# Opening of a two-layer decoder trunk: weights requested beside the tokens, taps loaded in three parts, later token tiles split straight from PSUM

## The chip, the core and the metric

The kernel runs on one core of a Trainium2 chip. The metric is device time of one execution in microseconds; lower is better. The kernel before takes 1495.84 us (median of three runs, 1494.45 to 1497.25).

## What is computed

One inference step of a two-layer trunk on 336 tokens (16 meta, 256 prompt, 64 sample tokens) of width 1024. Each layer has two token mixers beside each other and a channel mixer: a dense SwiGLU in layer 0, top-2-of-8 experts in layer 1. The change touches only what stands ahead of the first projection, and that projection's inputs:

```python
hn = _rmsnorm(h, norm1_g[l])
u = hn @ w_in[l]
pool_out, pool_buf = _pool_mixer(pool_pasts[l], u[..., :POOL_WIDTH], ...)
conv_out, conv_buf = _conv_module(conv_pasts[l], u[..., POOL_WIDTH:], conv_dw_w[l], ...)
h = h + jnp.concatenate([pool_out, conv_out], axis=-1) @ w_out[l]
```

`conv_dw_w` holds the taps: 31 rows of 512 channels for each of the two layers.

## The kernel before

Activations are kept transposed: channels on partitions, 336 tokens along the free axis, so `h` is eight tiles (k = 0 to 7) of 128 x 336. Every product is made in three matmuls, high x high, low x high and high x low (`mm3`, L1674 to L1676): ScalarE (ACT) makes the high part of an operand by a copy that rounds, VectorE (DVE) the low part by a subtraction. Weights come in slots of 128 x 2048 numbers (1 MB). SyncE (SP) asks for slot n into one of six buffers `raw`, ACT makes `w_hi`, DVE makes `w_lo`, in program order; semaphores tie them together. There is no scheduler: the order on each engine is the order of the code.

The opening, in the order of the work:

- **SP** asks for the tokens in five pieces into `x_tok` (L530): meta, three of the prompt, the sample. The first three count on `x_first`, the last two on `x_landed`. It then waits for `x_first`, asks for slot 0 in two halves of 512 KB (L563, L564), waits until the first half is in, and only then asks for slots 1, 2 and 4 (L567); slots 3 and 5 need no load. The next slot waits for DVE to be done with slot 0.
- **ACT's queue** asks for six small parameter vectors (`par_rows`, L863) and, in one transfer, for the taps (`dw_rows`, 31 partitions of two rows of 2 KB, L865).
- **TensorE (PE)** runs `keep_busy` matmuls of 128 columns that nobody reads (12 calls, L1711; a call shows as two records), waits for all tokens, turns them by 24 transposes into eight PSUM banks (L1724; the parameters are turned after k = 3, L1721), and runs 10 more `keep_busy` calls. A bank of a later k is reused when an earlier tile has been copied out (`evac`).
- **DVE** copies k = 0 to 3 from PSUM to `h` (L1183) and the parameters (L1185), makes `w_lo` of slot 0's first half (L1188), then `x_lo` of k = 0 to 3 (L1176), `w_lo` of the second half (L1193), `x_lo` of k = 4 to 7, and `w_lo` of slot 1 (L497).
- **ACT** makes `w_hi` of the first half (L979), copies k = 4 to 7 from PSUM to `h` (L983), makes `x_hi` of k = 0 to 3 from `h` (L872), `w_hi` of the second half (L986), `x_hi` of k = 4 to 7, `w_hi` of slot 1 (L488), squares the tokens for the norm (L882, summed along the way), and goes on to slot 2.
- **PE** then runs slot 0: 24 matmuls for k = 0 to 3 as soon as the first half and each `x_lo` are there, 24 for k = 4 to 7, then turns the taps (L1789), runs slot 1 (48 matmuls), spreads the norm's factors (L1706) and turns the past states, which GpSimd (POOL) asks for once the second half of slot 0 has landed (L671).

Of the kernel before, what the change touches and what calls it, by code (L numbers as in the profile page):

```python
# [6 lines left out]
F32 = mybir.dt.float32  # L7
# [3 lines left out]
ALU = mybir.AluOpType  # L11
ACT = mybir.ActivationFunctionType
# [4 lines left out]
MM_BANKS = 6  # L17
# [6 lines left out]
def hybrid_trunk(nc, x_prompt, x_sample, state_pool, state_conv, meta_tokens, norm1_g, w_in, pool_w,  # L24
# [15 lines left out]
    KD = D // P  # L40
    TP = META + SEQ
    T = TP + DB * DS
# [20 lines left out]
    TAPW = NB * STEPS  # L63
    ZERO = P - BLK
    VAR_AT = ((0, 1, 2), (1, 1, 5))
    WARM = (12, 10)

    W_AT, D_AT = (0, 1, 2, 4, 6, 9), (3, 5, 7, 8)
    S_POOL_W, S_PW, S_OUT = 10, 11, 12
# [5 lines left out]
    MIX_BASE = [0, DOWN_BASE + sum(len(x) for x in DOWN_PARTS)]  # L75
# [22 lines left out]
    GROUP = {}  # L98
# [32 lines left out]
    with ExitStack() as ctx:  # L131
# [10 lines left out]
        h = sb("h", [P, KD, T])  # L142
# [13 lines left out]
        NG1, NG2, PSC, DWB, LNG, LNB = (0, KD), (16, KD), (32, NG), (40, KC), (48, KC), (56, KC)  # L156

        def col(l, which, k):
            c = which[0] + l * which[1] + k
            return params[:, c:c + 1]  # L160
# [9 lines left out]
        x_hi = sb("x_hi", [P, KD, T], F32R, dense)  # L170
# [352 lines left out]
        def _(sp):  # L523
# [23 lines left out]
            for n, (src, nk, ncol) in enumerate(SLOTS):  # L547
                if is_diag(n):

                    continue  # L550
                if n - W_AT[5] in MIX_BASE:
                    for half in (0, 1):
                        turn_tiles(MIX_BASE.index(n - W_AT[5]), half)
                if n >= RAW:
                    reuse(n)
                    if is_diag(n - RAW):
                        _, l, c = SLOTS[n - RAW][0]
                        sp.wait_ge(mm_done, GROUP[("conv", l, c)] + 1)
                dst = raw[:, n % RAW, 0:nk * ncol].rearrange("p (k n) -> p k n", k=nk)
                if n == 0:  # L560

                    sp.wait_ge(x_first, 16 * (len(PIECES) - 2))
                    sp.dma_start(dst[:, 0:nk // 2], src[:, 0:nk // 2]).then_inc(half_landed, 16)  # L563
                    sp.dma_start(dst[:, nk // 2:nk], src[:, nk // 2:nk]).then_inc(landed[0], 16)  # L564
                    sp.wait_ge(half_landed, 16)
                    continue
                sp.dma_start(dst, src).then_inc(landed[n % RAW], 16)  # L567
                if FFN_BASE + RAW <= n <= FFN_BASE + RAW + CHUNKS:
                    c = n - FFN_BASE - RAW
                    for dst in ([xg_chunks[c]] if c < CHUNKS else []) + [obuf_chunks[c]]:  # L570
                        sp.dma_start(dst.rearrange("p (k n) -> p k n", k=KD),
                                     ones[:].unsqueeze(1).broadcast_to([P, KD, P])).then_inc(filled, 16)
# [283 lines left out]
        def _(act):  # L856
# [4 lines left out]
            for (at, n), w in ((NG1, norm1_g), (NG2, norm2_g), (PSC, pool_scale), (DWB, conv_dw_b),  # L861
                               (LNG, conv_ln_g), (LNB, conv_ln_b)):
                act.dma_start(par_rows[at:at + L * n, :], w.rearrange("l (k p) -> (l k) p", p=P)  # L863
                              ).then_inc(par_landed, 16)
            act.dma_start(dw_rows[:], conv_dw_w.rearrange("l t c -> t l c")).then_inc(taps_landed, 16)  # L865

            def x_hi_parts(i, l, which, ks=range(KD)):
                for k in ks:
                    if k == 0:
                        act.wait_ge(evac, max(h_group(i, 0), GROUP[("params",)] + 1))  # L870
                    act.wait_ge(evac, h_group(i, k))
                    nc.scalar.activation(x_hi[:, k, :], h[:, k, :], ACT.Copy, scale=col(l, which, k)  # L872
                                         ).then_inc(x_hi_done, 1)
# [103 lines left out]
            half = SLOT // 2  # L977
            act.wait_ge(half_landed, 16)
            nc.scalar.activation(w_hi[:, 0, 0:half], raw[:, 0, 0:half], ACT.Copy).then_inc(half_hi_done, 1)  # L979
            for k in range(KD // 2, KD):  # L980
                act.wait_ge(evac, GROUP[("x", k)])
                act.wait_ge(mm_done, GROUP[("x", k)] + 1)
                nc.scalar.activation(h[:, k, :], ps[:, GROUP[("x", k)] % MM_BANKS, 0:T], ACT.Copy).then_inc(evac, 1)  # L983
            x_hi_parts(0, 0, NG1, range(KD // 2))
            act.wait_ge(landed[0], 16)
            nc.scalar.activation(w_hi[:, 0, half:SLOT], raw[:, 0, half:SLOT], ACT.Copy).then_inc(hi_done, 1)  # L986
            split_at[0] = 1
            x_hi_parts(0, 0, NG1, range(KD // 2, KD))
            mixer_layer(0)


# [132 lines left out]
        def _(dve):  # L1124
# [48 lines left out]
            def x_lo_parts(i, l, which, ks=range(KD)):  # L1173
                for k in ks:
                    dve.wait_ge(x_hi_done, KD * i + k + 1)
                    nc.vector.scalar_tensor_tensor(x_lo[:, k, :], h[:, k, :], col(l, which, k),  # L1176
                                                   x_hi[:, k, :].bitcast(F32), ALU.mult, ALU.subtract
                                                   ).then_inc(x_lo_done, 1)


            for k in range(KD // 2):
                made(("x", k))
                nc.vector.tensor_copy(h[:, k, :], bank(("x", k))[:, 0:T]).then_inc(evac, 1)  # L1183
            made(("params",))
# [3 lines left out]
            nc.vector.tensor_tensor(w_lo[:, 0, 0:half], raw[:, 0, 0:half], w_hi[:, 0, 0:half].bitcast(F32), ALU.subtract  # L1188
                                    ).then_inc(half_lo_done, 1)
            dve.wait_ge(evac, GROUP[("params",)] + 1)  # L1190
            x_lo_parts(0, 0, NG1, range(KD // 2))
            dve.wait_ge(hi_done, 1)
            nc.vector.tensor_tensor(w_lo[:, 0, half:SLOT], raw[:, 0, half:SLOT], w_hi[:, 0, half:SLOT].bitcast(F32),  # L1193
                                    ALU.subtract).then_inc(lo_done, 1)
            split_at[0] = 1
            dve.wait_ge(evac, GROUP[("x", KD - 1)] + 1)
            x_lo_parts(0, 0, NG1, range(KD // 2, KD))

            def copy_states(l):
                for i, (_, rows) in enumerate(state_dsts(l)):  # L1200
# [460 lines left out]
        def _(pe):  # L1661
            def bank(name):
                return ps[:, GROUP[name] % MM_BANKS, :]
# [96 lines left out]
            def mixer_layer(l):  # L1760
# [9 lines left out]
                if l == 0:  # L1770
                    outs = [group(("win", 0, 2 * WIN_ORDER[0] + i)) for i in (0, 1)]
                    hi, lo = dense_slot(0, 256)
                    for q in (0, 1):
                        if q:
                            split_ready(0)
                        else:
                            pe.wait_ge(half_lo_done, 1)
                        for i in (0, 1):
                            cols = slice(P * i, P * (i + 1))
                            for k in range(q * KD // 2, (q + 1) * KD // 2):  # L1780
                                pe.wait_ge(x_lo_done, k + 1)
                                ins = mm3(outs[i][:, 0:T], hi[:, k, cols], lo[:, k, cols], x_hi[:, k, :], x_lo[:, k, :],
                                          k == 0, k == KD - 1)
                            if q:
                                ins.then_inc(mm_done, 1)

                    pe.wait_ge(taps_landed, 16)
                    for o in range(L * KC):
                        ins = nc.tensor.transpose(TAP_BANK[:, TAPS * o:TAPS * (o + 1)],  # L1789
                                                  dw_rows[:, o // KC, P * (o % KC):P * (o % KC + 1)],  # L1790
                                                  ident[0:TAPS, 0:TAPS])
                    ins.then_inc(taps_turned, 1)
                else:
                    w_in_slot(0)
                    token_sums(("norm", 2 * l), sqs, sq_ready, 2 * l)
# [349 lines left out]
```

## Time and profile before

| | us |
|---|---|
| median of three runs | 1495.84 |
| lowest, highest | 1494.45, 1497.25 |
| span of the profiled execution | 1493.8 |
| first matmul of slot 0 in the profiled execution | 19.74 |
| first matmul of slot 1 | 27.92 |

The profile lists each engine's instructions with start and duration, counted from the first instruction. The span is 2.0 us below the median of the runs; the runs also count what lies around it.

### The profile page before, as it was taken

How to read it: one execution, taken by the hardware profiler on the slowest of the kernel's cores; microseconds unless marked ns; L12 is line 12 of the kernel's file. 1: busy time of each engine (PE TensorE's matmuls, PEld its weight loads, DVE VectorE, ACT ScalarE, POOL GpSimd, SP SyncE). 2: the span in 40 equal slices, each digit the busy share in tenths (PEclk: the TensorE clock that was granted, in tenths of full speed). 3: DMA queues.
4: the chain of work that ended last, by engine and by line, in shares of the span. 5: the costliest groups of instructions: out<-in, count | busy, mean ns of one | idle time of the engine just before them, and what ended most of it. 6: DMA issues, size and time to landing. Idle time of an engine off the chain costs nothing.

```text
span 1493.8 us, 21275 instructions
## 1 busy us (share of the span) xinstructions
PE 1461.5 (98%) x7895; PEld 1263.8 (85%) x7895; DVE 1182.0 (79%) x976; ACT 915.1 (61%) x740; POOL 202.1 (14%) x224
## 2 busy tenths in 40 slices
PE   8999999999999999999999999999999999999995
PEld 7879999999979977888888888888888888888884
DVE  4888655544686688888888888888888888888887
ACT  4253433333224587777777777777777777777773
POOL 1465000002344047500000000000000000000002
PEclk9999999999999999999999999999999999999997
DMA  7556996353284399999999999999999999999993
GB/s 203 159 188 207 334 286 198 95 173 113 64 253 161 119 364 400 384 395 377 390 364 385 386 361 384 379 379 382 374 382 371 376 385 361 382 388 370 382 379 113
DMA packets 249680, 453.56 MB, mean 304 GB/s; under 512 B 9605, under 2 KB 99781, under 8 KB 249631
## 3 DMA queue, kind: packets, MB, share of 16 engines
q1 hardware_dynamic: 245056, 442.33, 83.4%
q0 software_dynamic: 2960, 9.73, 2.0%
q10 hardware_dynamic: 1615, 0.85, 0.2%
q8 instruction: 30, 0.49, 0.1%
q14 instruction: 19, 0.16, 0.0%
HBM read 426.51 MB, written 26.37 MB: 303 GB/s over the span
## 4 chain that ended last, share of the span: by engine, by line
PE 66%; DVE 2%; ACT 1%; issue 1%; DVEq 0%; ACTq 0%
PE ps L1676 21%; PE ps L1674 21%; PE ps L1675 21%; PE ps L2044 2%; ACT w_hi L512 0%; PE ps L2034 0%; PE ps L2023 0%; DVE w_lo L517 0%; PE ps L1921 0%; PE ps L1757 0%; DVE yt L1656 0%; PE ps L2112 0%; DVE w_lo L1312 0%; PE ps L2113 0%; PE ps L1872 0%
## 5 line engine op out<-in xcount | busy, mean ns | idle before, releaser
L517 DVE TENSOR_TENSOR w_lo<-raw,w_hi 128x2048 fp32r<-128x2048 f32 x336 | 764.5, 2290 | 117.6 <-ACT w_hi L512 116.3
L512 ACT ACTIVATE w_hi<-raw 128x2048 fp32r<-128x2048 f32 x334 | 639.5, 1915 | 123.4 <-PE ps L1676 122.2
L1676 PE MATMUL ps<-w_hi,xg_lo 128*128 128x512 f32 x896 | 351.4, 392 | 0.0
L1674 PE MATMUL ps<-w_hi,xg_hi 128*128 128x512 f32 x896 | 350.9, 392 | 0.0
L1675 PE MATMUL ps<-w_lo,xg_hi 128*128 128x512 f32 x896 | 350.7, 391 | 0.0
L1675 PEld LDWEIGHTS ps<-w_lo,xg_hi 128*128 128x128 f32 x896 | 168.3, 188 | 37.2
L1674 PEld LDWEIGHTS ps<-w_hi,xg_hi 128*128 128x128 f32 x896 | 168.3, 188 | 36.7 <-DVE w_lo L517 0.2
L1676 PEld LDWEIGHTS ps<-w_hi,xg_lo 128*128 128x128 f32 x896 | 168.3, 188 | 36.1
L1674 PE MATMUL ps<-x_hi,w_hi 128*128 128x336 f32 x580 | 186.3, 321 | 5.9 <-DVE x_lo L1176 2.5
L1675 PE MATMUL ps<-x_lo,w_hi 128*128 128x336 f32 x580 | 183.6, 317 | 0.0
L1676 PE MATMUL ps<-x_hi,w_lo 128*128 128x336 f32 x580 | 182.9, 315 | 0.0
L1674 PE MATMUL ps<-w_hi,ft_hi 128*128 128x512 f32 x448 | 180.4, 403 | 0.4 <-DVE w_lo L517 0.4
L1676 PE MATMUL ps<-w_hi,ft_lo 128*128 128x512 f32 x448 | 176.0, 393 | 0.0
L1675 PE MATMUL ps<-w_lo,ft_hi 128*128 128x512 f32 x448 | 175.4, 392 | 0.0
L497 DVE TENSOR_TENSOR w_lo<-raw,w_hi 128x2048 fp32r<-128x2048 f32 (+3 forms) x39 | 83.9, 2150 | 56.0 <-ACT w_hi L488 54.2
L801 POOL DMA_INDIRECT og<-obuf,out_row_i x6 | 10.2, 1706 | 830.3 <-SPq L619 828.8
L488 ACT ACTIVATE w_hi<-raw 128x2048 fp32r<-128x2048 f32 (+3 forms) x41 | 70.2, 1723 | 76.9 <-PE ps L1676 69.3
L1674 PEld LDWEIGHTS ps<-x_hi,w_hi 128*128 128x128 f32 x580 | 109.0, 188 | 9.7 <-issue 5.7
L1675 PEld LDWEIGHTS ps<-x_lo,w_hi 128*128 128x128 f32 x580 | 108.9, 188 | 0.4
L1676 PEld LDWEIGHTS ps<-x_hi,w_lo 128*128 128x128 f32 x580 | 108.7, 187 | 0.0
L1676 PEld LDWEIGHTS ps<-w_hi,ft_lo 128*128 128x128 f32 x448 | 84.1, 188 | 18.6
L1674 PEld LDWEIGHTS ps<-w_hi,ft_hi 128*128 128x128 f32 x448 | 84.2, 188 | 17.4 <-DVE w_lo L517 1.2
(283 smaller groups left out, 1576.1 us busy)
## 6 DMA issues: line engine op xcount, KB each, us to landing
raw<-in_moe_w_gate_dram SPq DMA_DIRECT2D x112, 1024.0 KB, 7.2
raw<-in_moe_w_up_dram SPq DMA_DIRECT2D x112, 1024.0 KB, 7.4
raw<-in_moe_w_down_dram SPq DMA_DIRECT2D x112, 1024.0 KB, 7.3
raw<-in_w_in_dram SPq DMA_DIRECT2D x11, 1024.0 KB, 5.2
raw<-in_ffn_w_gate_dram SPq DMA_DIRECT2D x11, 1024.0 KB, 6.0
raw<-in_ffn_w_up_dram SPq DMA_DIRECT2D x11, 1024.0 KB, 6.4
raw<-in_w_out_dram SPq DMA_DIRECT2D x8, 1024.0 KB, 7.7
obuf<-ones SPq DMA_DIRECT2D x15, 512.0 KB, 7.9
```

The source lines that it names most:

```text
L488: nc.scalar.activation(hi, r, ACT.Copy).then_inc(hi_done, 1)
L497: nc.vector.tensor_tensor(lo, r, hi.bitcast(F32), ALU.subtract).then_inc(lo_done, 1)
L512: nc.scalar.activation(hi, r, ACT.Copy).then_inc(hi_done, 1)
L517: nc.vector.tensor_tensor(lo, r, hi.bitcast(F32), ALU.subtract).then_inc(lo_done, 1)
L801: nc.gpsimd.indirect_dma_start(out=og[:, i, t, :], out_offset=None, in_=obuf, in_offset=bass.IndirectOffsetOnAxis(ap=out_row_i[:, i, t:t + ...
L1674: nc.tensor.matmul(out, a_hi, b_hi, start=start, stop=False)
L1675: nc.tensor.matmul(out, a_hi, b_lo, start=False, stop=False)
L1676: return nc.tensor.matmul(out, a_lo, b_hi, start=False, stop=stop)
L2044: ins = nc.tensor.transpose(T_[:, P * k:P * (k + 1)], act_f[:, P * k:P * (k + 1)], ident[:])
```

## The change

- SP no longer waits: it asks for both halves of slot 0 and for slots 1, 2 and 4 right behind the tokens.
- The taps are loaded in three parts, of rows 0 to 15, 16 to 29, and row 30; PE waits for all three.
- `keep_busy` runs 24 calls ahead of the tokens and 6 behind the transposes (before: 12 and 10).
- For k = 4 to 7 ACT makes `x_hi` and DVE `x_lo` from the PSUM bank, not from `h`; the copies into `h` come after them and after `w_hi` of slot 1. The second half of slot 0 is made after k = 5.

```diff
-    WARM = (12, 10)
+    WARM = (24, 6)
+    TAP_LOADS = ((0, 16), (16, 30), (30, 31))
+    EARLY = KD // 2
@@ SP
                 if n == 0:
-                    sp.wait_ge(x_first, 16 * (len(PIECES) - 2))
                     sp.dma_start(dst[:, 0:nk // 2], src[:, 0:nk // 2]).then_inc(half_landed, 16)
                     sp.dma_start(dst[:, nk // 2:nk], src[:, nk // 2:nk]).then_inc(landed[0], 16)
-                    sp.wait_ge(half_landed, 16)
                     continue
@@ ACT
-            act.dma_start(dw_rows[:], conv_dw_w.rearrange("l t c -> t l c")).then_inc(taps_landed, 16)
+            for t0, t1 in TAP_LOADS:
+                act.dma_start(dw_rows[t0:t1], conv_dw_w[:, t0:t1, :].rearrange("l t c -> t l c")
+                              ).then_inc(taps_landed, 16)
...
-            for k in range(KD // 2, KD):
-                act.wait_ge(evac, GROUP[("x", k)])
-                act.wait_ge(mm_done, GROUP[("x", k)] + 1)
-                nc.scalar.activation(h[:, k, :], ps[:, GROUP[("x", k)] % MM_BANKS, 0:T], ACT.Copy).then_inc(evac, 1)
-            x_hi_parts(0, 0, NG1, range(KD // 2))
+            x_hi_parts(0, 0, NG1, range(EARLY))
+            def x_hi_banks(ks):
+                for k in ks:
+                    act.wait_ge(mm_done, GROUP[("x", k)] + 1)
+                    nc.scalar.activation(x_hi[:, k, :], ps[:, GROUP[("x", k)] % MM_BANKS, 0:T], ACT.Copy,
+                                         scale=col(0, NG1, k)).then_inc(x_hi_done, 1)
+            x_hi_banks(range(EARLY, EARLY + 2))
             act.wait_ge(landed[0], 16)
...
-            x_hi_parts(0, 0, NG1, range(KD // 2, KD))
+            x_hi_banks(range(EARLY + 2, KD))
+            split_to(MIX_BASE[0] + W_AT[1])
+            for k in range(EARLY, KD):
+                act.wait_ge(evac, GROUP[("x", k)])
+                act.wait_ge(x_lo_done, k + 1)
+                nc.scalar.activation(h[:, k, :], ps[:, GROUP[("x", k)] % MM_BANKS, 0:T], ACT.Copy).then_inc(evac, 1)
@@ DVE
+            def x_lo_banks(ks):
+                for k in ks:
+                    dve.wait_ge(x_hi_done, k + 1)
+                    nc.vector.scalar_tensor_tensor(x_lo[:, k, :], bank(("x", k))[:, 0:T], col(0, NG1, k),
+                                                   x_hi[:, k, :].bitcast(F32), ALU.mult, ALU.subtract
+                                                   ).then_inc(x_lo_done, 1)
+            x_lo_banks(range(EARLY, EARLY + 2))
             dve.wait_ge(hi_done, 1)
...
-            dve.wait_ge(evac, GROUP[("x", KD - 1)] + 1)
-            x_lo_parts(0, 0, NG1, range(KD // 2, KD))
+            x_lo_banks(range(EARLY + 2, KD))
@@ PE
-                    pe.wait_ge(taps_landed, 16)
+                    pe.wait_ge(taps_landed, 16 * len(TAP_LOADS))
```

SP's queue after the tokens, before:

```order
L530 DMA x_tok<-in_x_sample_dram 64x1024
L563 DMA raw<-in_w_in_dram 128x4x256 [waits x_first]
L564 DMA raw<-in_w_in_dram 128x4x256
L567 DMA raw<-in_w_in_dram 128x8x256 [waits half_landed]
L567 DMA raw<-in_w_in_dram 128x8x256 x2
L567 DMA raw<-in_w_in_dram 128x8x256 [waits lo_done]
```

and in the changed kernel:

```order
L532 DMA x_tok<-in_x_sample_dram 64x1024
L564 DMA raw<-in_w_in_dram 128x4x256
L565 DMA raw<-in_w_in_dram 128x4x256
L567 DMA raw<-in_w_in_dram 128x8x256 x3
L567 DMA raw<-in_w_in_dram 128x8x256 [waits lo_done]
```

No request has moved; the two waits are gone, and the first that is left is the one for the buffer of slot 0.

ACT from the taps' load to the token squares, before:

```order
L865 DMA dw_rows<-in_conv_dw_w_dram 31x2x512
L979 ACT_TABLE_LOAD
L979 ACTIVATE w_hi<-raw 128x1024 [waits half_landed]
L983 ACTIVATE h<-ps 128x336 [waits mm_done,evac] x4
L872 ACTIVATE x_hi<-h,params 128x336 [waits evac] x4
L986 ACTIVATE w_hi<-raw 128x1024 [waits landed0]
L872 ACTIVATE x_hi<-h,params 128x336 [waits evac] x4
L488 ACTIVATE w_hi<-raw 128x2048 [waits landed1]
L882 ACTIVATE y,nt<-x_tok 112x1024
```

and in the changed kernel:

```order
L866 DMA dw_rows<-in_conv_dw_w_dram 16x2x512
L866 DMA dw_rows<-in_conv_dw_w_dram 14x2x512
L866 DMA dw_rows<-in_conv_dw_w_dram 1x2x512
L981 ACT_TABLE_LOAD
L981 ACTIVATE w_hi<-raw 128x1024 [waits half_landed]
L874 ACTIVATE x_hi<-h,params 128x336 [waits evac] x4
L988 ACTIVATE x_hi<-ps,params 128x336 [waits mm_done] x2
L993 ACTIVATE w_hi<-raw 128x1024 [waits landed0]
L988 ACTIVATE x_hi<-ps,params 128x336 [waits mm_done] x2
L490 ACTIVATE w_hi<-raw 128x2048 [waits landed1]
L1000 ACTIVATE h<-ps 128x336 [waits x_lo_done,evac] x4
L884 ACTIVATE y,nt<-x_tok 112x1024
```

The four copies into `h` have moved from ahead of the first `x_hi` to behind `w_hi` of slot 1, and two `x_hi` have moved ahead of slot 0's second half.

DVE from the first half of slot 0 to slot 1, one piece of the difference:

```order
 SCALAR_TENSOR_TENSOR x_lo<-h,params,x_hi 128x336 [waits x_hi_done] x3
+SCALAR_TENSOR_TENSOR x_lo<-ps,params,x_hi 128x336 [waits x_hi_done] x2
 TENSOR_TENSOR w_lo<-raw,w_hi 128x1024 [waits hi_done]
-SCALAR_TENSOR_TENSOR x_lo<-h,params,x_hi 128x336 [waits x_hi_done,evac]
-SCALAR_TENSOR_TENSOR x_lo<-h,params,x_hi 128x336 [waits x_hi_done] x3
+SCALAR_TENSOR_TENSOR x_lo<-ps,params,x_hi 128x336 [waits x_hi_done] x2
```

Two `x_lo` have moved ahead of `w_lo` of the second half, and none waits for a copy into `h` any more.

## Rows read from the trace of the kernel before

**Rows 1.** Two stages: us, busy us (records) of PE, PEld, DVE, ACT, POOL; clock, DMA, GB/s
```profile
20.00:62.00 42.00, 41.56 (x345) 38.26 (x348) 31.66 (x49) 17.66 (x25) 11.88 (x6) 1.00 0.56 145
...
520.00:1470.00 950.00, 948.19 (x4283) 777.75 (x4282) 835.71 (x487) 714.18 (x484) 76.21 (x59) 1.00 1.01 375
```

**Rows 2.** PE in order of time: start, us, line, operation [idle before <- releaser]
```profile
1.88 4.67 PE L1711 MATMUL ps<-ones,ident 128*128 128x128 f32 x24 [1.88 <-POOLq L640]
8.96 2.47 PE L1724 MATMUL ps<-ident,x_tok 112*128 112x112 f32 x12 [2.40 <-DMA x_tok<-in_x_sample_dram]
...
19.74 0.39 PE L1674 MATMUL ps<-x_hi,w_hi 128*128 128x336 f32 x1 [2.52 <-DVE x_lo L1176]
...
27.92 0.42 PE L1674 MATMUL ps<-x_hi,w_hi 128*128 128x336 f32 x1
...
35.41 0.73 PE L1706 MATMUL ps<-scratch,ones 112*128 112x336 f32 x2
```

**Rows 3.** ACT in order of time, opening
```profile
15.61 1.06 ACT L979 ACTIVATE w_hi<-raw 128x1024 fp32r<-128x1024 f32 x1 [10.44 <-DMA raw<-in_w_in_dram]
16.57 1.88 ACT L983 ACTIVATE h<-ps 128x336 f32<-128x336 f32 x4
18.35 1.96 ACT L872 ACTIVATE x_hi<-h,params 128x336 fp32r<-128x336 f32 x4
...
23.03 1.91 ACT L488 ACTIVATE w_hi<-raw 128x2048 fp32r<-128x2048 f32 x1
24.84 1.05 ACT L882 ACTIVATE y<-x_tok 112x1024 f32<-112x1024 f32 x1
...
27.86 0.19 ACT L882 ACTIVATION_READ_ACCUMULATOR scratch<-x_tok 112x1 f32 x1
```

**Rows 4.** DVE in order of time, opening
```profile
9.78 2.19 DVE L1183 COPY h<-ps 128x336 f32<-128x336 f32 x4 [9.78 <-PE ps L1724]
11.89 0.21 DVE L1185 COPY params<-ps 128x64 f32<-128x64 f32 x1
16.70 1.23 DVE L1188 TENSOR_TENSOR w_lo<-raw,w_hi 128x1024 fp32r<-128x1024 f32 x1 [4.59 <-ACT w_hi L979]
19.03 2.01 DVE L1176 SCALAR_TENSOR_TENSOR x_lo<-h,params,x_hi 128x336 fp32r<-128x336 f32 x4 [1.10 <-ACT x_hi L872]
...
24.97 2.29 DVE L497 TENSOR_TENSOR w_lo<-raw,w_hi 128x2048 fp32r<-128x2048 f32 x1 [0.53 <-ACT w_hi L488]
...
30.83 0.51 DVE L1168 TENSOR_TENSOR scratch<-ident,nt 112x336 f32<-112x336 f32 x1
```

**Rows 5.** SP's requests in order of time
```profile
7.33 0.41 SPq L563 DMA_DIRECT2D raw<-in_w_in_dram  x1
...
15.60 7.31 SPq L567 DMA_DIRECT2D raw<-in_w_in_dram  x4
```

**Rows 6.** Transfers asked for in the first 20 us: KB each, us to landing
```profile
state_io<-in_state_conv_dram POOLq DMA_DIRECT2D x2, 240.0 KB, 8.0
...
dw_rows<-in_conv_dw_w_dram ACTq DMA_DIRECT2D x1, 124.0 KB
```

**Rows 7.** Stretches of 2 us, columns as in rows 1
```profile
10.00:12.00 2.00, 2.00 (x11) 1.60 (x10) 1.84 (x5) 0.00 (x0) 0.00 (x0) 0.50 0.97 324
12.00:14.00 2.00, 2.00 (x13) 2.00 (x12) 0.10 (x1) 0.00 (x0) 0.00 (x0) 0.50 0.08 30
```

**Rows 8.** Line 1711 alone: us, PE and PEld busy (records), clock, DMA, GB/s
```profile
2.00:5.00 3.00, 3.00 (x14) 3.00 (x15) 1.00 0.86 232
```

**Rows 9.** Stretches with transposes, columns as in rows 1
```profile
134.00:137.00 3.00, 3.00 (x27) 2.85 (x26) 1.74 (x4) 0.58 (x1) 2.15 (x4) 1.00 1.09 345
...
501.00:506.00 5.00, 4.96 (x24) 4.71 (x25) 4.53 (x19) 4.00 (x11) 0.93 (x2) 0.50 0.22 79
...
507.00:508.00 1.00, 1.00 (x10) 1.00 (x9) 0.28 (x2) 0.62 (x2) 0.53 (x2) 0.86 0.72 201
```

More of the change, by code:

```diff
@@ L1178, in x_lo_parts @@
                                                    ).then_inc(x_lo_done, 1)
-            for k in range(KD // 2):
+            for k in range(EARLY):
                 made(("x", k))
@@ L1190, in _ @@
             dve.wait_ge(evac, GROUP[("params",)] + 1)
-            x_lo_parts(0, 0, NG1, range(KD // 2))
+            x_lo_parts(0, 0, NG1, range(EARLY))
+            def x_lo_banks(ks):
[5 more added lines that the diff above has]
+            x_lo_banks(range(EARLY, EARLY + 2))
             dve.wait_ge(hi_done, 1)
```

## The prediction, made before the changed kernel ran

> **What bounds the kernel now.** I read the stages first. Once the first projection runs, PE is busy for 41.56 of the 42 us from 20 to 62, and for 948.19 of 950 us in the expert stage [rows 1]. Nothing there is timed from the start of the program: each load waits for a buffer, each operation for its operands. So a microsecond by which PE begins earlier should reach the end.
>
> Then PE's own list. The first useful matmul starts at 19.74, released by DVE's first `x_lo`; the tokens were in at 8.96 [rows 2]. Going back from 19.74: `x_lo` starts at 19.03, once ACT has made `x_hi` at 18.35; ahead of that ACT copied four tiles into `h` (1.88 us), and ahead of that it made `w_hi` of the first half, at 15.61, after 10.44 us of waiting for that half [rows 3, 4]. So the opening is bound by the first half of slot 0, asked for at 7.33 and usable at 15.6, 8.3 us for 512 KB [rows 5].
>
> Why so late? From 10 to 12 the DMA engines move 324 GB/s at a busy share of 0.97; from 12 to 14 they move 30 GB/s at 0.08, about one engine of sixteen [rows 7]. One engine is behind with its share. The taps are the suspect: 124 KB from only 31 partitions, in the same stretch [rows 6]. The trace lists no engine numbers, so this is read from the shares.
>
> **The change part by part.** Times are those of the profiled execution, start of the span at 0.
>
> *Tokens and warm-up.* PE still begins turning at 8.96 if the tokens land as before. The longer warm-up is 48 records. The first 24 end at 6.55; 14 records take 3 us at the low clock [rows 2, 8], 0.21 each, so 24 more cost 2.6 us at twice that clock and 5.1 at the low one: PE is free at 9.1, at the latest 11.7. I take 9.1, because the rate had doubled before 6.55 (24 records at 0.21 would have taken 5.1, not 4.67). That is 0.1 late. Transposes at the full clock would give at most 0.3 back, but the DVE copies behind them take 0.55 each [rows 4] and set the pace; I count nothing.
>
> *DVE up to the parameters.* Four copies and the parameters: 9.78 to 12.10 [rows 4]; with the 0.1, 12.2. Unchanged.
>
> *The first half of slot 0.* No wait ahead of the request, so its bytes follow the tokens'. 0.52 MB at 324 GB/s [rows 7] are 1.6 us: in at about 10.5. If both halves arrive mixed, 12.1. If engines that finish their tokens early go straight on, 9.5. `w_hi` (1.06) then ends at 11.6, the two ends being 10.6 and 13.2. DVE is free at 12.2, so at the value I take the half is hidden behind DVE; at the upper end it costs 1.0. This rests on the taps no longer holding one engine. The Trainium skill, "DMA: Bandwidth & Descriptors", section "Why a DMA increments its semaphore by 16 and not by 1", has a transfer use the largest number of engines up to 16 that divides its outermost size: 31 rows give 1, the new parts 16, 14 and 2. By that rule the half lands as I take it, and without the split it would land as late as before, whatever SP does; no run here shows it yet.
>
> *First product.* `w_lo` of the half from 12.2, 1.23: 13.4. ACT makes `x_hi` of k = 0 meanwhile (about 0.5, from 12.2). `x_lo` of k = 0 takes a quarter of 2.01, 0.5: 13.9. From its end to PE it took 0.2 before (19.03 + 0.5 to 19.74): PE starts at 14.1. The ACT copies into `h`, 1.88 us of the old path, are off it.
>
> *Is the rest in time?* PE runs slot 0 and the taps in 27.92 − 19.74 = 8.2 us [rows 2]. The second half is wanted when 24 of 48 matmuls are done, about 3.8 later, at 17.9. ACT: `x_hi` of k = 0 to 3 to 14.2, of k = 4 and 5 from PSUM to 15.2, `w_hi` of the second half to 16.2. DVE: six `x_lo` to 16.4, `w_lo` of the half to 17.6. It fits by 0.3. The rows give PSUM reads of 336 columns 0.47 on ACT (1.88 for four) against 0.49 from SBUF, and 0.55 on DVE, so a PSUM read costs between −0.02 and +0.05; I take 0. With all four at the upper end it still fits. k = 6 and 7 follow at 18.1 and 18.6; wanted at 18.8 and 19.2. Slot 1: ACT `w_hi` 17.2 to 19.1, DVE 2.29 to 21.4; wanted at 22.3, it fits by 0.9.
>
> *What now waits longer on ACT.* The copies into `h` (1.88) end at 21.0, the token squares (24.84 to 28.05, 3.2) at 24.2. On DVE the factor chain ended 3.3 after the squares (30.83 + 0.51 against 28.05) [rows 3, 4]: 27.5. PE's spread stood at 35.41, now 29.8: 2.3 us in hand. If that cover were gone, PE would wait for the spread. The banks of k = 4 and 5 are wanted for slot 1 at 22.3 and copied by 20.0. The past states, asked for when the second half is in (about 12.5) and 8.0 in flight [rows 6], are there by 21, wanted after 29.8. The taps have until 21.7. SP's earlier requests for slots 1, 2 and 4 cost PE nothing: 3 MB at 324 GB/s is over by 22, slot 1 by about 16.
>
> *Sum.* 19.74 to 14.1 is 5.6 us. The span goes from 1493.8 to 1488.2; on the median of the runs, 2.0 above the span, 1495.84 − 5.6 = 1490.2.
>
> **The rivals.**
>
> *Clock falls in the opening.* Before, the granted clock was 0.50 from 10 to 14, after PE had idled 2.40 us ahead of 8.96 [rows 2, 7]. Now PE goes from warm-up to transposes with no such gap, then about 1.3 us of warm-up and 1 us idle. The same 2.52 us of idle ahead of 19.74 left the clock at 1.00 [rows 1, 2], and so did transposes at 134 to 137; against that, it was 0.50 from 501 to 506, also among transposes, and came back to 0.86 in 507 to 508 before much else had run [rows 9]. If it fell at 12.4 and stayed down some 7 us, as in both falls, PE would have 5 us of matmuls at half rate: a loss of 2.5, gain 3.1, 1492.7. The Trainium skill, "TensorE: Matmul & The Clock Gate", section "Part 4: PE-mode transpose", says that transposes do not count as activity in the same way, which would bring this rival on; the stretch at 134 to 137 speaks against it, that at 501 to 506 for it. Chance 0.12.
>
> *The taps still hold an engine.* Then the half is usable at 15.6, `w_lo` ends at 17.93 as before, `x_lo` follows at once (18.4), PE at 18.6: 1.1 gained, 1494.7. Against it: only the stretch with the taps shows such a tail, and all other transfers there have 8, 16 or more partitions in even numbers. Chance 0.05.
>
> *Slower: the tokens share the engines with the weights.* All requests now stand beside each other. If they were served evenly, tokens (1.38 MB) and 4.19 MB of weights would need 17.2 us at 324 GB/s from about 2 us on: tokens in at 19, 10 later, against 5.6 gained, 1500. It decides from 14.6 as the landing of the tokens. For it: same engines, nothing holds the weights back. Against: one queue asks for both, tokens first, and the rate fell to one engine's work only when one was behind, which reads as each engine serving its requests in order. If only the two halves share, the tokens are 1 to 1.5 late; that is in the forecast's own range. Chance 0.05.
>
> **How the numbers follow.** Forecast 0.76: 1490.2, own range 1488.6 to 1492.0 (the upper end takes 1.0 for a mixed half or late tokens and 0.8 for a later rise of the clock in the warm-up; the lower 0.3 from faster transposes and the 1.4 by which runs lie below their median). Clock 0.12, taps 0.05, slower 0.05, and 0.02 for no difference in that nothing reaches the end. The range to hold 8 in 10 is 1488.4 to 1493.2, taking in the clock rival. A measurement tells 0.2%, 3.0 us: faster means below 1492.85. Faster: 0.75 of the forecast's 0.76 and half of the clock's 0.12, 0.81; same: 0.13; slower: 0.06.
>
> **What would show it.** Right: one DMA stretch at over 300 GB/s from the tokens to past 16 us without one at 30; `w_hi` of the half starting near 10.6; DVE never idle between 9.8 and 16.4; PE's first matmul at 14.1, slot 1 at 22.3, the spread at 29.8 without a wait; clock 1.00 from 6 us on. Wrong: tokens later than 9.1 (slower rival), `w_hi` near 15.6 (taps), 0.50 anywhere between 12 and 20 (clock), or a new wait of PE ahead of the second half, the taps or the spread.

## The result, and the profile after

The changed kernel takes 1487.93 us (median of four runs, 1486.94 to 1489.01), the kernel before beside it 1496.42 us (four runs, 1494.45 to 1497.25): a ratio of 0.9944 with a 95% interval of 0.9932 to 0.9956, 8.5 us faster. The prediction was 1490.2 us with a range from 1488.4 to 1493.2; the time lies 0.5 us below its lower end.

Two stretches of the opening and the two stages of [rows 1], in the kernel after; columns as there:

```profile
10.00:12.00 2.00, 2.00 (x21) 1.79 (x20) 1.60 (x4) 0.61 (x1) 0.00 (x0) 1.00 1.10 326
12.00:14.00 2.00, 2.00 (x20) 1.89 (x18) 1.80 (x4) 2.00 (x5) 0.47 (x1) 1.00 1.11 350
...
20.00:62.00 42.00, 41.56 (x361) 37.23 (x360) 31.34 (x46) 13.74 (x21) 11.88 (x6) 1.00 0.55 135
520.00:1470.00 950.00, 946.24 (x4273) 775.87 (x4271) 836.53 (x488) 711.70 (x484) 74.61 (x59) 1.00 1.02 375
```

The stretch at 30 GB/s [rows 7] is gone: 326 GB/s is followed by 350. The clock is 1.00 where it was 0.50. (The last row's PE is less busy only because the expert stage ends within its window, at 1468.1.)

PE in order of time, against [rows 2]:

```profile
1.89 8.18 PE L1732 MATMUL ps<-ones,ident 128*128 128x128 f32 x48 [1.89 <-POOLq L640]
9.91 1.32 PE L1745 MATMUL ps<-ident,x_tok 112*128 112x112 f32 x12
...
12.56 1.52 PE L1732 MATMUL ps<-ones,ident 128*128 128x128 f32 x12
14.32 0.39 PE L1695 MATMUL ps<-x_hi,w_hi 128*128 128x336 f32 x1 [0.25 <-DVE x_lo L1188]
...
22.49 0.42 PE L1695 MATMUL ps<-x_hi,w_hi 128*128 128x336 f32 x1
...
29.99 0.73 PE L1727 MATMUL ps<-scratch,ones 112*128 112x336 f32 x2
```

ACT, against [rows 3], and DVE, against [rows 4], both in order of time:

```profile
11.38 1.06 ACT L981 ACTIVATE w_hi<-raw 128x1024 fp32r<-128x1024 f32 x1 [4.96 <-DMA raw<-in_w_in_dram]
12.35 1.96 ACT L874 ACTIVATE x_hi<-h,params 128x336 fp32r<-128x336 f32 x4
14.21 0.95 ACT L988 ACTIVATE x_hi<-ps,params 128x336 fp32r<-128x336 f32 x2
```

```profile
10.40 1.75 DVE L1195 COPY h<-ps 128x336 f32<-128x336 f32 x4 [10.40 <-PE ps L1745]
12.07 0.21 DVE L1197 COPY params<-ps 128x64 f32<-128x64 f32 x1
12.47 1.23 DVE L1200 TENSOR_TENSOR w_lo<-raw,w_hi 128x1024 fp32r<-128x1024 f32 x1 [0.20 <-ACT w_hi L981]
13.62 2.00 DVE L1188 SCALAR_TENSOR_TENSOR x_lo<-h,params,x_hi 128x336 fp32r<-128x336 f32 x4
15.54 1.03 DVE L1209 SCALAR_TENSOR_TENSOR x_lo<-ps,params,x_hi 128x336 fp32r<-128x336 f32 x2
```

The first half of slot 0 is used from 11.38, not 15.61, and from the first product to the spread PE is earlier by 5.4 us (at the spread, 35.41 to 29.99). That is what was forecast. But the span fell by more, from 1493.8 to 1486.9. The difference is found by cutting both traces at the same instructions:

| stretch, us | before | after |
|---|---|---|
| start to DVE's first copy of the spread factors, layer 0 | 36.18 | 30.76 |
| to the same copy in layer 1 | 362.02 | 363.37 |
| to the first gather of tokens for the experts | 108.86 | 108.75 |
| to the last expert matmul's start | 964.90 | 964.79 |
| to the end (the tail) | 21.81 | 19.27 |

The second stretch is 1.3 longer after, since the clock falls once at 82 (granted 0.57 from 82 to 86). The tail is 2.5 shorter, and that no step of the prediction had. The tail in the kernel before, PE in order of time:

```profile
1471.96 0.40 PE L1676 MATMUL ps<-w_hi,ft_lo 128*128 128x512 f32 x1
1474.46 0.46 PE L2112 MATMUL ps<-xg_hi,sel_t 128*112 128x512 f32 x1 [2.11 <-DVE xg_lo L1632]
1474.76 0.40 PE L2113 MATMUL ps<-xg_lo,sel_t 128*112 128x512 f32 x1
1477.82 0.77 PE L2112 MATMUL ps<-xg_hi,sel_t 128*112 128x512 f32 x1 [2.66 <-issue]
```

and after:

```profile
1467.66 0.40 PE L1697 MATMUL ps<-w_hi,ft_lo 128*128 128x512 f32 x1
1470.20 0.46 PE L2133 MATMUL ps<-xg_hi,sel_t 128*112 128x512 f32 x1 [2.14 <-DVE xg_lo L1653]
1470.50 0.39 PE L2134 MATMUL ps<-xg_lo,sel_t 128*112 128x512 f32 x1
1470.73 0.39 PE L2133 MATMUL ps<-xg_hi,sel_t 128*112 128x512 f32 x1
```

Ahead of the six pairs of matmuls that form the output PE waits for DVE in both. Before, PE stops again behind the first pair, for 2.66 us put down to "issue": nothing that the profile shows held it. After, the pairs run through. The stop is in the chain of work that ended last, before:

```profile
1475.15 2.66 issue
```

and behind it, in that chain, stand the ten other matmuls, 0.43 us apart in place of 0.23, as the granted clock fell to 0.50 inside the stop, at 1476.7. After, the last six are slow too, from 1471.6, but that chain no longer runs over these matmuls: from `xg_lo` on it is DVE and ACT,

```profile
1469.84 2.40 DVE yt L1647 x2
...
1473.04 4.02 ACT hn L1035 x12
```

so the tail gains less than the stop and the slow matmuls took together. In the list of transfers of 1475 to 1476, before, stands

```profile
q8 instruction: 1, 0.02, 5.5%
```

a 16 KB fetch of instructions, at 1475.4, inside that stop.

### The profile page after: what moved, and what is told of

The parts are those of the page before. It is cut to its first block, busy times and chain, and to the rows that moved or that the text cites. A ratio compares the mean times of both kernels' runs of the same rounds, so it can differ in the third digit from the quotient of the medians.

```text
span 1486.9 us, 21308 instructions
## 1 busy us (share of the span) xinstructions
PE 1460.8 (98%) x7911; PEld 1265.1 (85%) x7911; DVE 1181.1 (79%) x976; ACT 914.6 (62%) x740; POOL 200.5 (13%) x224
## 4 chain that ended last, share of the span: by engine, by line
PE 67%; DVE 2%; ACT 1%; issue 1%; DVEq 0%; ACTq 0%
PE ps L1697 21%; PE ps L1695 21%; PE ps L1696 21%; PE ps L2065 2%; ACT w_hi L514 0%; PE ps L2055 0%; PE ps L2044 0%; DVE w_lo L519 0%; PE ps L1942 0%; ACT hn L1035 0%; PE ps L1972 0%; PE ps L1778 0%; DVE yt L1677 0%; DVE yt L1647 0%; DVE w_lo L1333 0%
## 5 line engine op out<-in xcount | busy, mean ns | idle before, releaser
L1697 PEld LDWEIGHTS ps<-w_hi,ft_lo 128*128 128x128 f32 x448 | 84.1, 188 | 18.6
```

What stands on the lines that cost most here:

```text
L1697: return nc.tensor.matmul(out, a_lo, b_hi, start=False, stop=stop)
```

## The experiments

Twelve kernels ran, each beside the kernel before. Times are medians, ratios carry their 95% interval. The expectations of the first two speak of theories A and B, as stated in them; the traces of the first four led to a third, C: PE's program reaches the chip in blocks, and the change's longer warm-up (8 calls, 32 PE instructions with their weight loads) moves a block's edge from between the output's matmuls to a place where PE waits anyway. "First product" is PE's first matmul of slot 0; the tail is counted here from DVE's first `o_lo` (`xg_lo` in the rows, L1632 before), 0.31 us ahead of the table's cut, so the table's 21.81 and 19.27 read 22.12 before and 19.58 after.

### Both kernels again

> The kernel before, unchanged. Theory A (the granted clock drifts): the opening is as before (first product at 19.7, spread of the norm at 35.4), the time within 0.2% of before, but the stretch from the spread to the end differs from the 1458.4 us of the first trace by up to 2 us, with falls of the granted clock at other places than 500 and 1477. Theory B (the change shortens the later part by itself): that stretch is again within 0.3 us of 1458.4, and its falls of the clock stand where they stood.

> The changed kernel, unchanged. Both theories: first product at 14.3, spread at 30.0, 5.4 us ahead of before, ratio 0.9935 to 0.9965. Theory A: spread to end anywhere from 1455 to 1459, the runs of this kernel 2 us apart among themselves. Theory B: spread to end within 0.3 us of 1456.9.

Before: 1495.67 us, ratio 0.9996 (0.9987 to 1.0005); first product 20.09, spread 35.77, tail 21.57 with 2.32 us of "issue" behind the first pair. After: 1487.04 us, 0.9944 (0.9930 to 0.9957); 14.11, 29.78, tail 19.45 with none. Here the clock does not fall at 82, and the second stretch is 362.04: that loss of 1.3 us comes and goes. The shorter tail stays. The two spans differ by 8.14 us (1493.36 to 1485.22): 5.99 up to the spread's copy and 2.12 in the tail. From the spread to the end it is 1457.6 and 1455.4 us, against 1458.4 and 1456.9 in the first pair: both miss theory B's 0.3 us, by the length of the stop (2.32 against 2.66) and by the fall at 82, though its claim that the change itself shortens the later part holds for the tail. Theory A's bounds take both in, but in the kernel before the clock falls where it fell (500 and 1476), not at other places as A had it.

### The changed kernel with the taps in one transfer

```diff
-    TAP_LOADS = ((0, 16), (16, 30), (30, 31))
+    TAP_LOADS = ((0, 31),)
```

> The changed kernel with the taps in one transfer of 31 partitions. If the taps hold one engine: DMA falls to about 25 GB/s for some us after 12, the first high part of the weights starts at 15 to 16, first product near 18.6, spread near 34.3, so 4 us slower than the changed kernel and 1 us faster than before (ratio 0.999). If the taps are innocent and the missing wait alone did it: first product at 14.3 as in the changed kernel.

1492.56 us, 0.9977 (0.9967 to 0.9988). ACT and PE in order of time, then the clock (last but two in its row):

```profile
15.22 1.06 ACT L981 ACTIVATE w_hi<-raw 128x1024 fp32r<-128x1024 f32 x1 [10.06 <-DMA raw<-in_w_in_dram]
```

```profile
18.16 0.62 PE L1695 MATMUL ps<-x_hi,w_hi 128*128 128x336 f32 x1 [4.26 <-DVE x_lo L1188]
```

```profile
20.00:22.00 2.00, 2.00 (x9) 2.00 (x9) 2.00 (x4) 1.88 (x3) 0.57 (x2) 0.50 1.12 376
```

With 31 rows in one transfer the half is usable 3.8 us later than in the changed kernel (15.22 against 11.38), near the 15.6 and 18.6 of the taps rival. The idle of 4.26 us then let the clock fall, and slot 0 took 10.05 us (to the taps at 28.21) in place of 7.56. The three parts are what brings the half in.

### The changed kernel without the splits from PSUM

The kernel before with the taps in three parts, no SP waits and the longer warm-up; ACT and DVE keep their old order.

```diff
+            for k in range(KD // 2, KD):
+                act.wait_ge(evac, GROUP[("x", k)])
+                act.wait_ge(mm_done, GROUP[("x", k)] + 1)
+                nc.scalar.activation(h[:, k, :], ps[:, GROUP[("x", k)] % MM_BANKS, 0:T], ACT.Copy).then_inc(evac, 1)
+            x_hi_parts(0, 0, NG1, range(KD // 2))
-            x_hi_parts(0, 0, NG1, range(EARLY))
-            x_hi_banks(range(EARLY, EARLY + 2))
```

> The kernel before with the taps in three parts, no wait on SyncE and 24 and 6 warm-up calls, but with the copies into h first and all tiles split from h. The four copies (1.9 us) come back between the first high part of the weights and the first of the tokens: first product at 15.5, spread at 31.2, 1.2 us slower than the changed kernel, 4.2 us faster than before (ratio 0.997). If another wait than these copies set the first product, it stays at 14.3.

1488.91 us, 0.9947 (0.9933 to 0.9960). First product 15.11, spread 30.76, tail 19.16. ACT copies into `h` at 11.95 and begins `x_hi` at 13.72, against 12.35 after. So the splits from PSUM are worth 0.8 to 1.0 us at the first product and at the spread, where 1.2 had been expected.

### The changed kernel with PE's program as long as before

```diff
-    WARM = (24, 6)
+    WARM = (22, 0)
```

> The changed kernel with 22 warm-up calls ahead of the transposes and none behind them, instead of 24 and 6: TensorE's program is then as long as that of the kernel before, 32 instructions shorter than in the changed kernel. Theory C (the tail is shorter in the changed kernel because the 32 added instructions move the boundary of a block of TensorE's program past the last matmuls): the opening is as in the changed kernel (first product 14.1 to 14.5, spread at 29.8 to 30.3), but the stretch from the last expert matmul to the end goes back from 19.5 to 21.6 to 22.1 us, with a wait of 2.3 to 2.7 us put down to issue between the output's matmuls; the time is about 1489.5. Rival D (the earlier opening itself shortens the tail): tail 19.2 to 19.6 us, no issue wait there, time about 1487.2. Both: with no calls behind the transposes the clock may fall in slot 0, which would add about 2.5 us ahead of the spread, to be read apart from the tail.

1489.35 us, 0.9951 (0.9934 to 0.9968). First product 13.98, as early as after; tail 21.35, and PE there reads

```profile
1467.70 0.46 PE L2133 MATMUL ps<-xg_hi,sel_t 128*112 128x512 f32 x1 [1.90 <-DVE xg_lo L1653]
1467.99 0.40 PE L2134 MATMUL ps<-xg_lo,sel_t 128*112 128x512 f32 x1
1470.38 0.77 PE L2133 MATMUL ps<-xg_hi,sel_t 128*112 128x512 f32 x1 [1.99 <-issue]
```

The stop is back, behind the same pair, with the early opening in place. So the opening is not what shortens the tail (rival D). Without calls behind the transposes PE idled 1.87 us and the clock fell (0.77 from 14 to 16, 0.50 from 16 to 18); first product to spread took 17.22 us, 1.55 more than after (15.67).

### Empty instructions in the kernel before

```diff
+            for _ in range(32):
+                pe.nop()
             pe.wait_ge(consts, 1)
```

> The kernel before with 32 empty instructions at the start of TensorE's program, where it has no input yet; nothing else is changed. Theory C (position of the code): opening as before (first product 19.7 to 20.1, spread 35.4 to 35.8), the stretch from the last expert matmul to the end 19.2 to 19.6 us instead of 21.6 to 22.1, no issue wait between the output's matmuls, time lower by about 2.4 us, ratio 0.9984. Rival D (the earlier opening shortens the tail): tail 21.6 to 22.1 us with the issue wait, ratio 1.000.

1495.56 us, 0.9996 (0.9987 to 1.0006); tail 21.52, 1.98 us of "issue" behind the first pair. As a test of C it is inconclusive: the profile counts 21275 instructions, just as before, so nothing shows that the empty ones reached the chip. It is one more run of the kernel before, and worth keeping as such: in this execution the transposes ran at the full clock, PE then idled 6.20 us ahead of the first product (19.97), the clock fell in slot 0, and the spread came at 37.75, 2.3 us later than in [rows 2].

### The kernel before with the taps in three parts, alone

```diff
-            act.dma_start(dw_rows[:], conv_dw_w.rearrange("l t c -> t l c")).then_inc(taps_landed, 16)
+            for t0, t1 in ((0, 16), (16, 30), (30, 31)):
+                act.dma_start(dw_rows[t0:t1], conv_dw_w[:, t0:t1, :].rearrange("l t c -> t l c")
+                              ).then_inc(taps_landed, 16)
```

> The kernel before with the taps loaded in three parts and nothing else. If the landing of the first half of the weights was held by the one engine that carried 31 rows of taps, the half asked for at 7.3 us lands by 10.5 to 11 and w_hi ends by 11.5 to 12.2 instead of 15.6; then the old order bounds the opening: copies of h and both splits of x one behind the other give the first product at 15.5 to 16.5 instead of 19.8, spread 31.2 to 32.2, gain 3.5 to 4.5 us there. Theory C: TensorE's program has its old length, so the tail stays at 21.6 to 22.1 us and the time is 1491.5 to 1492.5; rival D: tail 19.2 to 19.6, time about 1489.5. If the taps had not been what held the half, w_hi stays at 15 to 16 and the time within 0.5 us of before.

1491.37 us, 0.9968 (0.9955 to 0.9980). ACT:

```profile
10.73 1.06 ACT L981 ACTIVATE w_hi<-raw 128x1024 fp32r<-128x1024 f32 x1 [4.31 <-DMA raw<-in_w_in_dram]
12.00 2.05 ACT L985 ACTIVATE h<-ps 128x336 f32<-128x336 f32 x4 [0.21 <-PE ps L1726]
13.95 1.96 ACT L874 ACTIVATE x_hi<-h,params 128x336 fp32r<-128x336 f32 x4
```

The half asked for at its old place, behind the wait for tokens, is used from 10.73. The spread comes at 31.01: 4.4 of the opening's 5.4 us are the taps' split alone. The tail is 21.28 with 2.28 us of "issue", as C wants of a PE program of the old length.

### The changed kernel with SP's waits put back

```diff
                 if n == 0:
+                    sp.wait_ge(x_first, 16 * (len(PIECES) - 2))
                     sp.dma_start(dst[:, 0:nk // 2], src[:, 0:nk // 2]).then_inc(half_landed, 16)
                     sp.dma_start(dst[:, nk // 2:nk], src[:, nk // 2:nk]).then_inc(landed[0], 16)
+                    sp.wait_ge(half_landed, 16)
```

> The changed kernel with SyncE's two waits put back, so that the first half of slot 0 is asked for when the tokens have landed and slot 1 when that half has. The prediction's step: the half is asked for some 3.4 us later (6.9 to 7.4 us) but lands only 0 to 1 us later, as the transfers then share less; w_hi ends at 11.2 to 12.2, the first product comes at 14.1 to 15.0 and the spread at 29.8 to 31. So the waits are worth 0 to 1 us, and the time is 1487.2 to 1488.2 (tail 19.5 as TensorE's program is that of the changed kernel). A rival by which early asking is the main gain would give the first product at 17 or later and a time of about 1490.

1486.72 us, 0.9931 (0.9916 to 0.9947). First product 13.97, spread 29.63:

```profile
11.02 1.06 ACT L983 ACTIVATE w_hi<-raw 128x1024 fp32r<-128x1024 f32 x1 [4.60 <-DMA raw<-in_w_in_dram]
```

Beside the split taps the early requests are worth nothing: the half is used at 11.02 with the waits, at 11.38 and 11.17 without. The times are alike within their intervals, so this is no better kernel either.

### One call more, one call less

The kernel before with 13 or 11 calls ahead of the tokens in place of 12, which is four PE instructions more or fewer.

```diff
-    WARM = (12, 10)
+    WARM = (13, 10)
```

> The kernel before with one warm-up call more ahead of the transposes (13 and 10 instead of 12 and 10): two products and their two weight loads, four instructions, run between 6.5 and 7 us where TensorE waits for the tokens until 8.96 anyway. Theory C (a boundary between blocks of TensorE's program lies behind the first pair of the output's last matmuls in the kernel before, and the block behind it arrives some 2.3 us after it is asked for): four instructions move the boundary ahead of that first pair, where TensorE waits 2.2 us for VectorE in any case, so the issue wait behind the first pair is gone and the stretch from the last expert matmul to the end is 19.4 to 20.2 us instead of 21.6 to 22.1; opening unchanged; time lower by 1.4 to 2.5 us, ratio 0.9983 to 0.999. Rival E (not the position, but the earlier opening or the larger number of warm-up calls taken together makes the tail shorter): a single call does nothing, the wait of 2.0 to 2.7 us stays behind the first pair, tail 21.3 to 22.1.

```diff
-    WARM = (12, 10)
+    WARM = (11, 10)
```

> The kernel before with one warm-up call less ahead of the transposes (11 and 10): four instructions fewer. Theory C: the boundary moves behind the second pair of the output's last matmuls, so the issue wait of 2.0 to 2.7 us stands between the second and the third pair, not between the first and the second; tail 21.3 to 22.1 us and time as before. Rival E: the wait stays behind the first pair, as nothing but the number of calls has changed.

13 calls: 1497.64 us, 1.0008 (0.9999 to 1.0016), tail 21.78. 11 calls: 1496.02 us, 0.9998 (0.9987 to 1.0009), tail 20.92, below the 21.3 to 22.1 expected. PE's tail with 13,

```profile
1479.67 0.77 PE L2112 MATMUL ps<-xg_hi,sel_t 128*112 128x512 f32 x1 [4.88 <-issue]
1480.24 0.63 PE L2113 MATMUL ps<-xg_lo,sel_t 128*112 128x512 f32 x1
1480.67 0.63 PE L2112 MATMUL ps<-xg_hi,sel_t 128*112 128x512 f32 x1
```

and with 11:

```profile
1474.27 0.47 PE L2112 MATMUL ps<-xg_hi,sel_t 128*112 128x512 f32 x1 [1.74 <-issue]
1474.57 0.39 PE L2113 MATMUL ps<-xg_lo,sel_t 128*112 128x512 f32 x1
1474.80 0.39 PE L2112 MATMUL ps<-xg_hi,sel_t 128*112 128x512 f32 x1
1475.03 0.40 PE L2113 MATMUL ps<-xg_lo,sel_t 128*112 128x512 f32 x1
1477.57 0.77 PE L2112 MATMUL ps<-xg_hi,sel_t 128*112 128x512 f32 x1 [2.14 <-issue]
```

Four instructions move the stop by one pair, up with 13 and down with 11, 1470 us behind the edit. Two matmuls and their weight loads are four instructions, so the edge of a block is counted out to the pair. Rival E falls. What C had wrong is the price at 13: the stop ahead of the first pair was to hide in the wait for DVE and did not. DVE's `xg_lo` was ready at 1476.57, a fetch of 16 KB stands at 1477.1 and the pair at 1479.67: the fetch comes behind the wait and adds to it.

### The longer warm-up alone

```diff
-    WARM = (12, 10)
+    WARM = (24, 6)
```

> The kernel before with the change's warm-up alone (24 and 6 calls instead of 12 and 10), taps in one transfer, old order. Theory C: 32 instructions more put the boundary well ahead of the output's last matmuls: no issue wait there, tail 19.2 to 19.6 us as in the changed kernel. The opening: the first half of the weights still waits for the taps, so w_hi ends at 16 to 17 and the first product comes at 19.3 to 20.1; the 48 products now end near 7.5 to 8.5 ahead of the tokens, the transposes run at full speed, and the gap of some 7 us ahead of the first product may let the clock fall in slot 0 (2.5 us). Time lower by 2.2 to 2.8 us (1493.4) without that fall, about as before with it. Rival E (the earlier opening shortens the tail): tail 21.3 to 22.1, issue wait behind the first pair.

1495.03 us, 0.9991 (0.9983 to 1.0000). Tail:

```profile
1478.71 0.46 PE L2112 MATMUL ps<-xg_hi,sel_t 128*112 128x512 f32 x1 [1.89 <-DVE xg_lo L1632]
1479.00 0.39 PE L2113 MATMUL ps<-xg_lo,sel_t 128*112 128x512 f32 x1
1479.23 0.39 PE L2112 MATMUL ps<-xg_hi,sel_t 128*112 128x512 f32 x1
```

No stop, 19.25 us: these 32 instructions alone shorten the tail, with an opening that is not early at all. It was late: first product 20.52 after 6.85 us of idle, clock 0.50 from 20 to 26, spread at 38.82. The tail's 2.3 to 2.9 us and the opening's loss of 3.1 to 3.4 nearly cancel in this execution, and a fall of the clock at 91 adds 1.3 us, as the one at 82 did in the changed kernel. So the shorter tail is read from this trace; the median alone, with an interval that reaches 1.0000, would not show it.

### SP's waits gone, alone

```diff
-                    sp.wait_ge(x_first, 16 * (len(PIECES) - 2))
-                    sp.wait_ge(half_landed, 16)
```

> The kernel before without SyncE's two waits, taps in one transfer, everything else old. The prediction's step: the taps' one engine holds the semaphore of the first half wherever it was asked for, so w_hi starts at 15 to 15.7 instead of 15.6 to 16.0, the first product comes at 19.2 to 20.1, and the waits' removal is worth 0 to 0.6 us (ratio 0.9996 to 1.000). A rival by which the early request gets ahead of the taps: half usable at 10.5 to 11.5, first product at 15.5 to 16.5, gain of about 4 us. Tail 21.3 to 22.1 with the issue wait behind the first pair by theory C, as TensorE's program has its old length.

1493.62 us, 0.9987 (0.9978 to 0.9995):

```profile
14.41 1.06 ACT L977 ACTIVATE w_hi<-raw 128x1024 fp32r<-128x1024 f32 x1 [9.24 <-DMA raw<-in_w_in_dram]
```

The half is usable 1.2 to 1.6 us earlier than before, and the first product comes at 18.54. The expectation of 0 to 0.6 us missed: early requests help while the taps hold one engine, though far less than the split (10.73), and nothing once they don't. In this trace the taps' packets run until 16.5, and the half is in at 14.41, ahead of their end. The stop in the tail is there (1.99 us), as the program's length on PE is the old one; the tail is 20.75, below the 21.3 to 22.1 expected, with the granted clock back at 1.00 from 1479.7 to 1483.1, where it stayed at 0.50 in the kernel before.

## Why the prediction was wrong, step by step

**Failed: that the opening is all that changes.** The working said "Nothing there is timed from the start of the program", and took the 5.6 us of the first product as the whole sum; the longer warm-up was costed as PE time alone and found free. The first is true of loads and operands, yet the program's own instructions are counted from its start. The missing term is the tail, 2.1 to 2.5 us between the profiled pairs. The runs that set it: the same 32 instructions alone bring the short tail, their removal alone takes it away, four instructions move the stop by one pair. The other traces agree: all six executions with 24 and 6 calls run through, in tails of 19.2 to 19.6 us, and all six with a program of the old length stop behind the first pair, in tails of 20.8 to 22.1.

The mechanism, as far as the traces show it: two fetches of 16 KB stand at the end of each program, the first about when the expert stage ends (1471.7 before, 1467.3 after), the second 3.1 to 3.7 us later (1475.4, 1470.7), 0.4 to 1.0 us behind the end of PE's wait for `xg_lo`, wherever the edge lies (with 13 calls, 0.5 behind `xg_lo` itself). Where PE stops, it goes on 2.3 to 2.8 us after that second fetch; in the changed kernel it stands at the same place and PE runs on, which reads as what it needs having come with the first. An edge just ahead of the first pair costs about as much as one behind it (13 calls), so a wait of PE's does not hide it, as C had it; 28 instructions further ahead in the program (24 and 6 calls) it costs nothing. What lies between was not tried. The Trainium skill, "Runtime: NRT & Kernel Launch", section "Instruction fetch mechanics", has instructions come in blocks of 16 KiB, 256 of them, in sequence, and a taken branch to a place outside what is held force a fetch before the engine goes on. The trace agrees with the block: 30 fetches on the queue called q8, 491,520 bytes. Over the 26 gaps between them that hold no loop, before, PE ran 249 matmuls and weight loads per gap on average; this marks the queue as PE's. In the code a conditional pass for extra experts stands between the expert loop and the output, and the trace shows none taken; that the jump over it is why the block behind its target was not there in time was argued from this, not tried.

**Right, by steps of the opening.**

| step | forecast | after | again |
|---|---|---|---|
| transposes begin | 9.1 | 9.91 | 9.35 |
| `w_hi` of the half starts | 10.5 | 11.38 | 11.17 |
| first `x_lo` starts | 13.4 | 13.62 | 13.40 |
| first product | 14.1 | 14.32 | 14.11 |
| slot 1, first matmul | 22.3 | 22.49 | 22.28 |
| spread | 29.8 | 29.99 | 29.78 |

The half comes 0.7 to 0.9 late; that hid under DVE's copies, as the working said it would until 12.2, save for 0.2. The transposes begin late in the first execution because the warm-up's 48 records took 8.18 us where 7.2 was counted; faster copies (1.75 against 2.19) gave most of it back. Here the working misread two rows. It took [rows 8] for the low clock, while the row's clock reads 1.00, so that it shows a pace alone, 0.21 a record; that pace lasted to 5.5 us before, but to 7.2 and 6.1 in the two executions of the changed kernel. And it held that the copies set a pace of 0.55: one takes 0.50 to 0.51 in both kernels, and the transposes set the pace (twelve in 2.47 us before, 1.32 after). Reading the bank in PSUM costs what was taken: 0.95 and 1.03 for two tiles. PE does not wait for the second half, the taps or the spread.

**Right: the taps.** One edit apart, 15.22 against 11.38, and alone 10.73 against 15.61. The Trainium skill, "DMA: Bandwidth & Descriptors", section "Why a DMA increments its semaphore by 16 and not by 1", has a rule that gives 1 engine for 31 rows and 16, 14 and 2 for the parts. The two pairs of runs agree with it, with the stretch at 30 GB/s gone in the changed kernel. So do the packets, where the prediction had only shares: before, the taps' 62 packets of 2 KB run from 7.30 to 14.64 with never more than two overlapping; after, up to eight overlap, and the last ends at 10.27. All eight executions with one transfer and all six with three parts divide in this way. **Half right: "whatever SP does".** Without the split the early requests were worth 1.2 to 1.6 us of the half's landing, not nothing; with it they are worth nothing. The prediction worked out the half's 10.5 from the missing wait; with the waits back it is used at 11.02, so that step came near by luck: the split alone brings it.

**Rivals.** The clock did not fall in the opening of the changed kernel, with 24 transposes at 1.00; but it falls in kernels that leave a longer idle ahead of slot 0 (4.26, 5.85, 6.20 and 6.85 us, and in one 1.87 behind transposes without calls after them). Its price there was 2.1 to 2.6 us of slot 0 (1.55 in the last), near the 2.5 worked out. The tokens were in by 9.35 in the second execution, where PE went straight from its warm-up to the transposes, against 8.96 before: no sharing that would cost 10 us.

**The medians.** They differ by 8.5 us, the profiled pairs by 6.83 (1493.77 to 1486.94) and 8.14. The first pair has the fall at 82 on the changed kernel's side. Some of what is left can be executions of the kernel before whose clock falls in slot 0, like the one profiled with a spread at 37.75 (and, with one call more, 37.93); how often its runs do so the profiles don't tell.

## What to carry to other kernels

When a chain of requests ends on one slow transfer, look for a small transfer beside it that few engines carry: splitting 124 KB of taps gave 4.4 us, while asking earlier gave nothing on top. An edit that adds PE instructions moves the block edges behind it: here four instructions moved a stop by one pair, 1470 us later. Look at PE's "issue" idle in short stages behind a loop, and when a gain is larger or smaller than the stage that was edited, cut both traces at the same instructions before explaining it. Filler matmuls ahead of a wait are cheap, but their count can decide both the clock of what follows and where such an edge falls.

## What was not expected of the hardware

A fetch of 16 KB of PE's instructions came with 2.0 to 2.7 us of idle PE at one place, and it did not overlap a wait that stood ahead of it: 4.88 us idle in a row where the wait alone was some 2.2. The kernel before runs in two ways: its warm-up leaves the clock either low through the transposes, then 2.5 to 3.0 us idle and a full clock in slot 0 (spread at 35.4 to 35.9, the last with one call fewer), or high through them, then some 6 us idle and a fall in slot 0 (spread at 37.75, and 37.93 with one call more). And the clock's fall near 500, 2.8 us, stayed away in two executions (105.99 and 105.97 us for the stretch of 108.8), under kernels that differ from the others only in the opening.
